# First block of a decoder layer: order of the loads, grouping of two roots, place of one block's squares and of the convolution tables

### Which function is being tuned?

```python
def reference(x, mem, ...):                      # x (16, 2048, 1024), mem (16, 256, 1024), fp32
    h = rmsnorm(x, norm_mix_g)
    u = h @ w_in                                 # 1024 -> 1536 columns
    y_conv = silu(layernorm(causal_depthwise_conv(val * sigmoid(gate), dw_w, dw_b)))   # width 31
    y_pool = ((trailing mean over 2/4/8/16 rows) - u_pool) @ pool_w * pool_scale
    x = x + concat([y_conv, y_pool]) @ w_out
    x = x + memory_cross_attention(rmsnorm(x), rmsnorm(mem), w_q, w_kv, w_o)
    h = rmsnorm(x, norm_ffn_g)
    x = x + conv_ffn(h, w_up, dw_w, dw_b, w_down)   # 1024 -> 2 x 2816 -> 1024
    return rmsnorm(x, norm_final_g)
```

### Which lines change?

The loads of `w_in` chunks wait until the third row tile has landed, and the larger part of `vecs` until the fourth has. The first block's four roots of one tile become two roots of two tiles, and ScalarE squares all four tiles before it normalises them; the wait for `mask` goes behind the four evictions. The squares of block 1 stand ahead of the third `tanh` of block 0 instead of behind it, and block 1's root comes after the second gated product. VectorE's eight tables, which all were built during block 0 (two after each gated product), are spread: four in block 0 and four in block 1. `mask` gets a buffer of its own, the wait for the constants of `stat` moves from the first transpose to the first `stat`, and GpSimd no longer waits for the tables before it issues the loads of `poolw` and `w_out`.

```diff
@@ tensor
             def stat(b):
+                if b == 0:
+                    e.wait_ge(*cst.at("all"))
...
-            e.wait_ge(*cst.at("all"))
+            e.wait_ge(*cst.at("ident"))
             for i in range(4):
                 transposes("mix", i)
@@ scalar
             for t in range(4):
                 e.wait_ge(*d_xin[t].at(("mix", t)))
                 square("mix", t, xin[:, t, :])
-                if t:
-                    normed("mix", t - 1, xin[:, t - 1, :])
-                    load_next(1, t - 1)
-            normed("mix", 3, xin[:, 3, :])
-            load_next(1, 3)
+            for t in range(4):
+                normed("mix", t, xin[:, t, :])
+                load_next(1, t)
...
-                    if it == 0 and c == 2:
+                    if it == 0 and c == 1:
                         squares(1)
@@ vector
+            root("mix", 0, 2)
+            root("mix", 2, 2)
+            e.wait_ge(*d_gain.at(0))
             for i in range(4):
-                root("mix", i, 1)
-                if i == 0:
-                    e.wait_ge(*d_gain.at(0))
-                    e.wait_ge(*cst.at("mask"))
-                else:
-                    evict("mix", i - 1, hT[:, 0, :, (i - 1) * 128:i * 128], V_GMIX)
-            evict("mix", 3, hT[:, 0, :, 384:512], V_GMIX)
+                evict("mix", i, hT[:, 0, :, i * 128:(i + 1) * 128], V_GMIX)
...
             e.wait_ge(*d_vec.at(0))
+            e.wait_ge(*cst.at("mask"))
             for it in range(NB):
                 for c in range(4):
                     glu_out(it, c)
-                    if it == 0:
-                        table(8 + 2 * c)
-                        table(9 + 2 * c)
-                    if c == (1 if it else 2):
+                    if it < 2:
+                        for ct in (((8, 9), (), (10,), (11,)), ((12,), (13,), (14,), (15,)))[it][c]:
+                            table(ct)
+                    if c == 1:
                         if it + 1 < NB:
                             root("mix", (it + 1) * 4, 4)
@@ gpsimd
-            load_win(0)
             e.memset(identf, 0.0).then_inc(*cst.ev("zero"))
...
             e.tensor_copy(ident[:], identf).then_inc(*cst.ev("ident"))
-            load_win(1)
+            e.wait_ge(*d_xin[2].at(("mix", 2)))
+            for i in range(3):
+                load_win(i)
             e.memset(blk[:], 0.0).then_inc(*cst.ev("blk0"))
...
-            load_win(2)
...
             for i in range(3, 6):
                 load_win(i)
...
             e.wait_ge(*cst.at(("head", 3)))
-            e.wait_ge(*cwv.at("all"))
-            e.wait_ge(*cwd.at("all"))
             e.dma_start(out=poolw[:], in_=dpoolw).then_inc(*d_pw.ev(0, 16))
@@ sync
             e.dma_start(out=vecs[:, 0:V_FW], in_=dvec[:, 0:V_FW]).then_inc(*d_gain.ev(0, 16))
+            e.wait_ge(*d_xin[3].at(("mix", 3)))
             e.dma_start(out=vecs[:, V_FW:V_N], in_=dvec[:, V_FW:V_N]).then_inc(*d_vec.ev(0, 16))
```

More of the change, by code:

```diff
@@ L108, in emit_program @@
         invc = alloc([128, 4, 4, 4], F32, cur)
+        mask = alloc([128, 32], F32, cur)
         fH = alloc([128, 2, NFF, 2], F32, cur)
@@ L135, in emit_program @@
         identf = tmp[:, 0, :, :].rearrange("p a b -> p (a b)")[:, 0:128]
-        mask = tmp[:, 1, 0, 0:32]
         lst = alloc([128, 4, 128], F32, o)
@@ L712, in table @@
             def table(ct):
-                e.tensor_tensor(out=convw[:, ct], in0=mask.unsqueeze(1).to_broadcast([128, NJ * 4, 32]),
+                e.tensor_tensor(out=convw[:, ct], in0=mask[:].unsqueeze(1).to_broadcast([128, NJ * 4, 32]),
                                 in1=vcol(V_CW + ct * NJ * 4, NJ * 4).unsqueeze(2).to_broadcast([128, NJ * 4, 32]),
@@ L1058, in gpsimd @@
                 e.wait_ge(*cst.at(("blk", p) if p < 3 else "all"))
-            load_win(2)
-            e.tensor_tensor(out=mask, in0=identf[:, 0:32], in1=identf[:, 32:64], op=ALU.add).then_inc(*cst.ev("m0"))
+            e.tensor_tensor(out=mask[:], in0=identf[:, 0:32], in1=identf[:, 32:64], op=ALU.add).then_inc(*cst.ev("m0"))
             e.wait_ge(*cst.at("m0"))
-            e.tensor_tensor(out=mask, in0=mask, in1=identf[:, 64:96], op=ALU.add).then_inc(*cst.ev("m1"))
+            e.tensor_tensor(out=mask[:], in0=mask[:], in1=identf[:, 64:96], op=ALU.add).then_inc(*cst.ev("m1"))
             e.wait_ge(*cst.at("m1"))
-            e.tensor_tensor(out=mask, in0=mask, in1=identf[:, 96:128], op=ALU.add).then_inc(*cst.ev("m2"))
+            e.tensor_tensor(out=mask[:], in0=mask[:], in1=identf[:, 96:128], op=ALU.add).then_inc(*cst.ev("m2"))
             e.wait_ge(*cst.at("m2"))
-            e.tensor_scalar(out=mask, in0=mask, scalar1=0.5, scalar2=None, op0=ALU.mult).then_inc(*cst.ev("mask"))
+            e.tensor_scalar(out=mask[:], in0=mask[:], scalar1=0.5, scalar2=None, op0=ALU.mult).then_inc(*cst.ev("mask"))
             for i in range(3, 6):
```

### What did one profiled run look like?

One profiled execution on the slowest core, in us unless ns is written; L12 is line 12 of the kernel. 1 busy time (PEld: TensorE's weight loads), 2 busy tenths in 40 slices (PEclk: granted clock), 3 DMA queues, 4 the chain that ended last, 5 costly groups with the idle time before them and its releaser, 6 DMA issues.

```text
span 1746.5 us, 30315 instructions; the slowest of 8 cores (1728.0 to 1746.5 us)
## 1 busy us (share of the span) xinstructions
PE 1609.3 (92%) x8528; PEld 772.1 (44%) x8528; DVE 1198.4 (69%) x2349; ACT 834.9 (48%) x1695; POOL 550.8 (32%) x804
## 2 busy tenths in 40 slices
PE   3688988997966999999999999999999999999997
PEld 1344543554522444444444444444444444444433
DVE  4465566776733677767887878787677787777764
ACT  2343454443324666664665454454444544544431
POOL 4766533556000000000343333333223333333320
PEclk9889999999988999999999999999999999999999
DMA  8558766768665699995653554554556455554412
GB/s 178 113 111 197 163 156 163 202 190 211 114 185 155 164 216 215 201 216 182 227 195 105 169 180 152 193 162 141 181 156 201 139 163 176 162 153 144 134 65 79
DMA packets 149349, 288.56 MB, mean 165 GB/s; under 512 B 79584, under 2 KB 89952, under 8 KB 148320
## 3 DMA queue, kind: packets, MB, share of 16 engines
q1 hardware_dynamic: 133440, 219.89, 41.2%
q0 software_dynamic: 5952, 31.07, 11.2%
q10 hardware_dynamic: 9792, 35.66, 7.4%
HBM read 241.86 MB, written 61.87 MB: 174 GB/s over the span
## 4 chain that ended last, share of the span: by engine, by line
PE 72%; DMA 11%; DVE 7%; issue 5%; ACT 2%; SPq 1%; ACTq 1%; DVEq 0%; POOLq 0%; POOL 0%
PE pmb L269 68%; DMA t<-x 8%; PE pmb L316 2%; DMA x<-t 2%; DVE t L826 2%; ACT t L482 1%; DMA t<-t 1%; ACTq L570 1%; SPq L1133 1%; PE ptb L388 1%; DVE t L687 1%; PE ptb L277 1%; DVE t L685 0%; DVE t L783 0%; DVE t L689 0%
## 5 line engine op out<-in xcount | busy, mean ns | idle before, releaser
L269 PE MATMUL pmb<-t,t 128*128 128x512 bf16 x6816 | 1510.0, 383 | 62.5 <-ACT t L639 15.0
L269 PEld LDWEIGHTS pmb<-t,t 128*128 128x128 bf16 x6816 | 668.1, 99 | 875.6 <-issue 105.8
L826 DVE SCALAR_TENSOR_TENSOR t<-pmb,t,t 128x511 f32<-128x511 f32 x352 | 262.0, 744 | 105.4 <-POOL t L1030 81.3
L548 ACT ACTIVATE t<-pmb,t 128x512 f32<-128x512 f32 x352 | 274.7, 785 | 76.4 <-PE pmb L269 76.0
L1038 POOL TENSOR_TENSOR t<-t 128x512 bf16<-128x512 f32 x176 | 231.4, 1315 | 201.0 <-ACT t L554 148.9
L829 DVE SCALAR_TENSOR_TENSOR t<-pmb,t,t 128x510 f32<-128x510 f32 x352 | 263.5, 749 | 36.7
L471 ACT ACTIVATE t<-t 128x1024 bf16<-128x1024 f32 x132 | 139.3, 1056 | 200.2 <-DVE t L788 160.3
L788 DVE TENSOR_TENSOR t<-pmb,t 128x512 f32<-128x512 f32 x192 | 129.1, 687 | 121.2 <-PE pmb L269 99.7
L1030 POOL TENSOR_TENSOR t<-t,t 128x2 f32<-128x2 f32 x264 | 68.4, 259 | 440.1 <-ACT t L548 381.7
L554 ACT ACTIVATE t<-t 128x512 f32<-128x512 f32 x176 | 110.6, 628 | 74.0 <-DVE t L829 73.7
L547 ACT COPY t<-pmb 128x2 f32<-128x2 f32 x264 | 41.6, 158 | 170.3 <-PE pmb L269 169.6
(11 more groups left out here) (84 smaller groups left out, 951.8 us busy)
## 6 DMA issues: line engine op xcount, KB each, us to landing
t<-wub SPq DMA_DIRECT2D x176, 512.0 KB, 3.9
t<-x SPq DMA_DIRECT2D x96, 512.0 KB, 5.4
t<-x ACTq DMA_DIRECT2D x64, 512.0 KB, 11.2
x<-t SPq DMA_DIRECT2D x64, 512.0 KB, 5.7
out<-t SPq DMA_DIRECT2D x32, 512.0 KB, 5.1
wub<-w_up POOLq DMA_DIRECT2D x22, 512.0 KB, 9.1
t<-w_down POOLq DMA_DIRECT2D x11, 512.0 KB, 8.4
t<-t SPq DMA_DIRECT2D x128, 34.0 KB, 8.1
```

The lines of the kernel that those rows point to most:

```text
L269: ins = e.matmul(out, lhsT=l, rhs=r, start=(i == 0), stop=(i == n - 1))
L548: e.activation(out=aGV[n % NA][:, xi, :], in_=bk[:], func=AF.Identity, scale=vcol(V_FW + ch * 3 + 2), bias=vcol(V_FB + ch)).then_inc(*fa.e ...
L826: e.scalar_tensor_tensor(out=a[:, 1:512], in0=bk[:, 0:511], scalar=vcol(V_FW + ch * 3 + 1), in1=a[:, 1:512], op0=ALU.mult, op1=ALU.add).th ...
```

### How fast was the old version?

| | before |
|---|---|
| time, median of 3 | 1754.06 us |
| profiled execution: its own time / span of its slowest core | 1748.04 us / 1746.5 us |
| spans of the eight cores | 1728.0 to 1746.5 us |
| TensorE matmul busy | 1609.3 us (92%) |
| VectorE / ScalarE / GpSimd busy | 1198.4 / 834.9 / 550.8 us |
| chain that ended last: PE / DMA / DVE | 72% / 11% / 7% |
| DMA moved | 288.56 MB, mean 165 GB/s |

### What was expected?

The prediction took TensorE in the first 110 us to be bound by the loads and the chain they feed. 18 us gained less 3 us given back left 15: 1754 - 15 = 1739 us, 8 times in 10 between 1731 and 1749.

### Faster or slower?

New time over old: 0.9893, so faster.

| | before | after |
|---|---|---|
| time, median | 1752.62 us | 1734.44 us (1730.25 to 1739.76) |
| ratio, 95% interval | 1 | 0.9893 (0.9846 to 0.9939) |
| profiled execution: own time / span of the slowest core | 1748.04 / 1746.5 us | 1730.25 / 1728.7 us |
| TensorE matmul busy | 1609.3 us | 1607.0 us (93%) |
| VectorE / ScalarE / GpSimd busy | 1198.4 / 834.9 / 550.8 us | 1193.0 / 837.3 / 552.9 us |

The account below looks back on a forecast made before the run.

Parts of the forecast that it names:

- 18 us gained when TensorE goes on in block 1: Block 1: block 2's rows and w_out in by 64 us, TensorE resuming near 66 instead of 84.63 us; 18 us gained.
- 3 us given back by tables: Block 1: two VectorE tables ahead of block 2's root, 1.3 us each when alone, give back 3 us.
- The row tiles alone in front: Kernel start: x lands by 12 to 13 us, so the first projection starts near 22 us, 10 us earlier.
- w_in still comes as fast as TensorE takes it: First projection: w_in chunks, sharing queues with block 1's x, still arrive about as fast as TensorE takes them.
- The way to no gain that was named: First projection: late w_in starves it to 39 us and block 1's squares block the tanh; 1756 us, no separate chance given.
- The first burst moves the same bytes: First loads: burst still ends near 38 us; block 1's squares end near 37, its root near 40; rows' buffer freed 15 us earlier.
- Block 2's rows are asked for from 41 to 46 us: Second burst: rows asked for near 41 to 46 us instead of up to 66.35, w_out near 43, both in by 64.

### Why was the prediction right, and where its sum was not?

The prediction was 1739 us (1731 to 1749), made of 18 us gained when TensorE goes on in block 1 and 3 us given back by tables. The measured 1734.44 us lies in the range, and the mechanism held. Both terms were off in size: 14.0 and 5.5 us were measured, so 8.5 us instead of 15. These 8.5 us alone would have given 1745.6 us, still in the range; that the measured time is within 5 us of the forecast is luck, since it holds some 10 us that the sum does not explain.

**The main cause.** In block 1 TensorE stands still until ScalarE has squared block 2's rows, which wait for the second burst of transfers: 2 MB of rows and 2 MB of `w_out`. The change makes both start earlier. ScalarE asks for the rows from 47 instead of 56 us (a load follows its tile's normalisation by 1.2 us), GpSimd issues `w_out` at 44 instead of 59 us, the last of these rows is squared at 67.9 instead of 81.9 us, and block 1's first tanh moves from 82.9 to 68.9 us (medians over the cores). Before, `w_out` was issued between the second and the third of the four row tiles: two landed at 61 and 66 us, the other two only behind `w_out`, at 80 and 82. After, it goes ahead of all four and lands at 61, and the tiles follow by 68.

Each half is shown by itself. With `w_out` alone issued early, at 50 us, that tanh came at 75.9 and the first convolution at 93.3 us, against 98.7 before and 90.2 after. With the new load order and the two roots alone they came at 76.4 and 92.0. Both took 0.9921 of the time (0.9871 to 0.9972 and 0.9885 to 0.9957), but beside executions of the kernel before in which some cores had a lower granted clock; on the four cores with like clocks it was 0.995 for each. With the whole change but `w_out` held back to 55 us the tanh came at 75.5 and the convolution at 97.3 us: holding back `w_out` (with the small `poolw`) undoes 7.1 of the 8.5 us.

Step by step:

- *The row tiles alone in front start the projection 10 us earlier, near 22 us.* Nearly: 22.7 instead of 30.9 us, 8.2 us earlier. What the prediction passed over is that the load order needs the two roots: with the loads alone reordered the projection started at 28.8 us and the time did not change (1.0007), because with one root for each tile the last normalisations came 4.1 us apart.
- *w_in still comes as fast as TensorE takes it.* Right: TensorE waited for it 0 to 2.7 us by core. The way to no gain that was named, a projection starved of its weights, did not come.
- *The first burst moves the same bytes, so it ends near 38 us as before; block 1 is squared by 37, its root done at 40.* This is the step that failed. When the rows had landed and `w_in` was only being asked for, the transfers fell to 63 to 116 GB/s on every core for the slice from 9.75 to 13 us (163 to 215 before); on the slowest core they stayed at 111 to 172 GB/s for five slices, where they had run at 187 to 265, and the burst ended a slice later. There block 1's last square started at 42.29 us after 3.10 us of waiting for its load. Block 1 was normalised from 46.2 us (median), 8.6 us earlier instead of 15.
- *Block 2's rows are asked for from 41 to 46 us, w_out moves to about 43 us, and the pair is in by 64.* The issue of `w_out` was right (44.0). The rows were asked for from 47.4 to 56.2 us: besides the late start, the four requests are 8.7 us apart from first to last, as before (8.6), where the forecast had 5. The pair was in near 68, and the tanh gained 14.0 us, not 18.
- *Two tables ahead of block 2's root give back 3 us.* Too low. From block 1's first tanh to the first convolution took 15.8 us before and 21.3 after: 5.5 us given back. The three other kernels with all tables still in block 0 took 15.6 to 17.4, those with four tables in block 1 took 19.4 to 21.8. The prediction counted two tables of 1.3 us ahead of the root; on the slowest core that root ran from 77.9 to 82 us beside GpSimd's work, one integer step of it taking 1.05 us, and two more tables stood ahead of the evictions that the next transposes wait for.

The last point takes back most of what the early `w_out` and root add to the new first loads. Beside the kernel with the loads and the two roots alone, which leaves all tables in block 0 and `w_out` waiting for them, the whole change has block 1's first tanh 7.5 us earlier (68.9 against 76.4 us), but the first convolution only 1.8 us earlier (90.2 against 92.0), and no earlier when it was run once more (92.2). The loads, the two roots and the early `w_out` with the tables left where they were have not been tried together.

So 14.0 - 5.5 = 8.5 us are shown at the first convolution, where the prediction had 15. The measured 18 us are more. The median span of the cores went from 1734.6 to 1721.1 us, 5.0 us more than at that convolution; by stretches, each with its own median, the mixer from there to the first exponential gained 6.6 and attention 4.4 us, the ConvFFN nothing (926.7 and 926.6 us). Run once more, the changed kernel took 0.9954 of the time (0.9902 to 1.0006), which is 8 us and not clear of nothing for the slowest core; the mean span of all cores fell by 11.9 us there, with the convolution 6.5 us earlier. In the other profiles the stretch from the first convolution to attention lies between 460.0 and 467.8 us, in no order that the changes explain, and the wait in it that differs most is TensorE's for the residual additions, 0 to 18.6 us by core. That the change spares waits there was not shown, nor that it does not. How much of the 18 us beyond 8.5 belongs to the change stays open.

The Trainium skill, in "DMA: Bandwidth & Descriptors", section "Issuing engines are not separate DMA queues", states that transfers started by ScalarE, SyncE and GpSimd run on the same 16 DMA engines and interleave. The runs agree, and show that the shares need not be even: with `w_out` held back, from 59 to 71 us of the slowest core, GpSimd's queue moved 1.85 MB of `w_out` and ScalarE's queue 0.35 MB of rows, where in the 7 us from 48 to 55 the rows had moved 1.02 MB. Issued at 55 instead of 44 us, `w_out` delays what waits for the rows by 6.6 us.

### What carries over to other kernels?

When a block's start waits for a burst of transfers, look in the DMA view for idle slices ahead of the burst, and ask for each wait that keeps a transfer of the burst from being issued there whether it protects anything: here a wait for tables that a buffer of its own for `mask` made needless was worth 5.4 us at the first convolution by itself, the reordering of the first loads 2.5 us, and 6.7 us with the two roots that it needs. Look also at what the large load is issued among: rows that are needed first, asked for behind it, came behind it. A load order pays only as far as the code behind it can take the tiles at that rate, so read what each consumer waits for next, a root of 3 us as much as a DMA. Work moved out of one wait's way stands in the next one's: the tables moved to block 1 gave back 5.5 us. Follow a gain to the point where all branches join (here the first convolution) in every core before adding it up.

### What did the runs show of the hardware?

**VectorE's tables stretch beside GpSimd's.** In the change a pair of tables on VectorE takes 5.46 us while GpSimd builds its own eight; alone one takes 1.35 us. A table is one multiplication of 128x1152 elements. Timeline of the slowest core after:

```profile
23.16 18.97 POOL L1071 TENSOR_TENSOR t<-t,t 128x1152 bf16<-128x1152 f32 x8 [5.54 <-DMA t<-vecs]
...
30.52 5.46 DVE L713 TENSOR_TENSOR t<-t,t 128x1152 bf16<-128x1152 f32 x2
...
49.55 1.35 DVE L713 TENSOR_TENSOR t<-t,t 128x1152 bf16<-128x1152 f32 x1
```

The Trainium skill, in "SBUF — State Buffer", section "SBUF: two separate sides", says that VectorE operations with two SBUF inputs and GpSimd operations that read SBUF exclude each other on a shared pair of ports. The trace agrees: the pair takes twice its own 2.7 us, beside GpSimd operations of 2.4 us each.

**The cores of a pair do not run alike.** Each pair of neighbouring cores after has one that is ahead; the first pair:

```profile
core 0: 1706.3 us, clock 0.978
core 1: 1728.7 us, clock 0.973
```

Of cores 0 and 1, 2 and 3, 4 and 5, 6 and 7, one is 9 to 22 us ahead. It is 4 to 6 us ahead at the first convolution already (88.1 and 92.1 us on cores 0 and 1), and which one it is changes between runs (core 0 is ahead before and after, core 1 with the loads alone). The time is that of the one behind, so a median over the cores and the measured time need not move by the same amount.

**A load held back for another leaves a gap.** With `w_in` held until the third row tile has landed, its first chunk is issued at 10.0 to 11.7 us, by core, and lands at 15.6 to 19.9. In the slice from 9.75 to 13 us the transfers fall to 63 to 116 GB/s on all eight cores, from 163 to 215 in the same slice before, when `w_in` was under way from 1.55 us. In the next four slices the four cores that are ahead at the first convolution carry 161 to 256 GB/s, the four behind 93 to 175. An earlier issue of `w_in` was not tried.

**Rows asked for behind `w_out` land behind it.** In all eight profiles and on all their cores, a row tile of block 2 (512 KB) that ScalarE asked for before GpSimd issued `w_out` (2 MB) landed 3.9 to 8.3 us later (72 tiles), and one asked for behind it landed only after it, 8.1 to 20.2 us after being asked for (184 tiles). `w_out` itself took 15.1 to 21.2 us.
